# Scores of the next differential attention unit ahead of the value products of an older one

## The diff under test

On TensorE alone, the scores of a unit of group C with 512 keys are issued one step earlier, behind the transposes of that step and ahead of its value products and its other work. All other units keep their place, and so do VectorE and ScalarE.

```diff
+        ahead = lambda unit: unit["group"][0] == "C" and unit["subs"][0]["nk"] == 2 * S
+
         def pe_attention(pe, units, fill):
             ring, first = score_ring(units[0]), units[0]["s"][0]
+
+            def unit_scores(unit):
+                for n in range(len(unit["subs"][0]["qk"])):
+                    for s, sc in zip(unit["s"], unit["subs"]):
+                        if n == 0 and s - first >= ring:
+                            pe.wait_ge(*exp_ready.at(s - ring))
...
+                last.then_inc(*scores_ready.mark(unit["u"]))
+
             for i in range(len(units) + 3):
-                if i < len(units):
-                    unit = units[i]
...
-                    last.then_inc(*scores_ready.mark(unit["u"]))
+                if i < len(units) and not (i and ahead(units[i])):
+                    unit_scores(units[i])
                 pe_ada_turn_left(pe, i - 2)
                 if 2 <= i < len(units) + 2:
                     unit = units[i - 2]
...
                         last.then_inc(*probs_turned.mark(p["p"]))
+                if i + 1 < len(units) and ahead(units[i + 1]):
+                    unit_scores(units[i + 1])
                 if i >= 3 and units[i - 3]["now"]:
                     unit = units[i - 3]
```

More of the change, by code:

```diff
@@ L1363, in pe_wide_chunk @@
             pe.wait_ge(*(xn_ready.at(name) if c == last else xlo_ready.at((name, c))))
+        ahead = lambda unit: unit["group"][0] == "C" and unit["subs"][0]["nk"] == 2 * S
         def pe_attention(pe, units, fill):
             ring, first = score_ring(units[0]), units[0]["s"][0]
-            for i in range(len(units) + 3):
-                if i < len(units):
-                    unit = units[i]
[L1372 to L1383, removed]
-                    last.then_inc(*scores_ready.mark(unit["u"]))
@@ new lines, in unit_scores @@
+            def unit_scores(unit):
[3 more added lines that the diff above has]
+                            pe.wait_ge(*exp_ready.at(s - ring))
+                        q, k = sc["qk"][n]
+                        last = pe.matmul(score_bank(unit, s)[:, 0:sc["nk"]], q, k, start=n == 0,
+                                         stop=n == len(sc["qk"]) - 1)
+                for n in range(len(unit["subs"][0]["extra"])):
+                    for s, sc in zip(unit["s"], unit["subs"]):
+                        left, right, c0, width = sc["extra"][n]
+                        last = pe.matmul(score_bank(unit, s)[:, c0:c0 + width], left, right, start=False, stop=True,
+                                         skip_group_check=True)
+                last.then_inc(*scores_ready.mark(unit["u"]))
```

## What the kernel has to compute

```python
def diff_weights(q, k, v, lam):
    s = jnp.einsum('bqhmd,bkhmd->bhmqk', q, k).astype(jnp.float32) * (C_QK_DIM ** -0.5)
    p = jax.nn.softmax(s, axis=-1)
    w = (p[:, :, 0] - lam * p[:, :, 1]).astype(v.dtype)
    return jnp.einsum('bhqk,bkhd->bqhd', w, v)

def diff_attention_latent(q, k, v, kc, vc, lam):
...
    keys = jnp.concatenate([k, kc], axis=1)      # 256 latent + 256 context keys
    vals = jnp.concatenate([v, vc], axis=1)
    qb = jnp.moveaxis(q.reshape(b, nb, BLK, C_HEADS, 2, C_QK_DIM), 1, 0)
    o = lax.map(lambda qi: diff_weights(qi, keys, vals, lam), qb)
...
```

## The kernel as it stood

| what | value |
| --- | --- |
| median of 3 runs | 1543.21 us (1542.97 to 1545.77) |
| profiled execution, its own time | 1541.92 us |
| span of that execution | 1540.1 us |
| TensorE matmul busy | 1499.2 us, 97% |
| VectorE busy | 877.8 us, 57% |
| ScalarE busy | 710.6 us, 46% |
| scores, L1377, 256 matmuls | 61.5 us busy, 527 ns each |
| row maxima, L1453, 64 | 58.0 us busy; idle before them 59.8 us, of it 37.8 us until scores of L1377 |
| exponentials, L1434, 120 | 69.0 us busy; idle before them 18.9 us |
| chain that ended last | PE 88%, DVE 7%, ACT 3% |
| TensorE busy 660 to 680 us (layer 0) | 16.50 of 20 us |
| TensorE busy 1250 to 1270 us (layer 1) | 18.63 of 20 us |

### Its profile

How to read it: one execution, slowest core, us unless ns; L and a number is a source line. 1 busy time by engine, 2 the same in 40 slices (tenths; PEclk the granted TensorE clock), 3 DMA queues, 4 the chain that set the end, 5 groups by cost and what they waited for, 6 DMA issues and landing times.

```text
span 1540.1 us, 23658 instructions
## 1 busy us (share of the span) xinstructions
PE 1499.2 (97%) x9919; PEld 1269.2 (82%) x9919; DVE 877.8 (57%) x1261; ACT 710.6 (46%) x1075; POOL 132.5 (9%) x157
## 2 busy tenths in 40 slices
PE   8999999999999999989999999999999999999998
PEld 6888997878888888656778888888878966899998
DVE  5544566567778579777454332333247857655554
ACT  5445744356666354667233212221236457543434
POOL 3000100000000446202100000000002400000000
PEclk9999999999999999999999999999999999999999
DMA  9692358598888642802524232332363350555552
GB/s 313 211 285 83 110 176 288 185 297 284 283 289 272 105 147 86 267 5 24 161 68 132 83 109 88 104 94 91 95 199 123 110 164 1 165 192 180 178 177 69
DMA packets 228946, 242.30 MB, mean 157 GB/s; under 512 B 13096, under 2 KB 222472, under 8 KB 228712
## 3 DMA queue, kind: packets, MB, share of 16 engines
q1 hardware_dynamic: 226704, 238.19, 48.4%
q0 software_dynamic: 1600, 2.37, 1.7%
q10 hardware_dynamic: 536, 0.22, 0.1%
HBM read 239.71 MB, written 1.05 MB: 156 GB/s over the span
## 4 chain that ended last, share of the span: by engine, by line
PE 88%; DVE 7%; ACT 3%; DMA 1%; issue 1%; SPq 1%; DVEq 0%; ACTq 0%
PE bank L827 17%; PE bank L828 17%; PE bank L829 17%; PE score_banks L1377 3%; PE bank L1411 2%; PE bank L2078 2%; PE bank L2085 2%; PE bank L2081 2%; PE bank L1394 2%; PE score_banks L983 2%; PE bank L948 1%; DVE small L1453 1%; PE bank L949 1%; PE bank L950 1%; PE bank L983 1%; DVE w_lo L816 1%
## 5 line engine op out<-in xcount | busy, mean ns | idle before, releaser
L816 DVE TENSOR_TENSOR w_lo<-raw,w_hi 128x2048 fp32r<-128x2048 f32 (+1 forms) x143 | 324.6, 2270 | 231.3 <-ACT w_hi L804 230.6
L827 PE MATMUL bank<-xn_hi,w_hi 128*128 128x256 f32 (+1 forms) x1152 | 383.5, 333 | 2.1 <-DVE w_lo L816 1.1
L829 PE MATMUL bank<-xn_hi,w_lo 128*128 128x256 f32 (+1 forms) x1152 | 380.3, 330 | 0.0
L828 PE MATMUL bank<-xn_lo,w_hi 128*128 128x256 f32 (+1 forms) x1152 | 380.3, 330 | 0.0
L804 ACT ACTIVATE w_hi<-raw 128x2048 fp32r<-128x2048 f32 (+1 forms) x143 | 269.9, 1888 | 183.9 <-PE bank L829 76.8
L827 PEld LDWEIGHTS bank<-xn_hi,w_hi 128*128 128x128 f32 x1152 | 218.8, 190 | 26.0 <-issue 3.7
L829 PEld LDWEIGHTS bank<-xn_hi,w_lo 128*128 128x128 f32 x1152 | 218.8, 190 | 20.0
L828 PEld LDWEIGHTS bank<-xn_lo,w_hi 128*128 128x128 f32 x1152 | 218.9, 190 | 19.8
L827 PE MATMUL bank<-hid_hi,w_hi 128*128 128x256 f32 (+1 forms) x328 | 107.8, 329 | 0.6 <-DVE hid_lo L1142 0.6
L1925 DVE SCALAR_TENSOR_TENSOR xT<-bank,mod,xT 128x256 f32<-128x256 f32 x96 | 40.6, 478 | 117.0 <-PE bank L829 95.2
L828 PE MATMUL bank<-hid_lo,w_hi 128*128 128x256 f32 (+1 forms) x328 | 106.8, 326 | 0.0
(11 more groups left out here) (495 smaller groups left out, 2820.2 us busy)
## 6 DMA issues: line engine op xcount, KB each, us to landing
raw<-in_w_ada SPq DMA_DIRECT2D x48, 1024.0 KB, 5.4
raw<-in_w_in SPq DMA_DIRECT2D x30, 1024.0 KB, 7.6
raw<-in_w_gate SPq DMA_DIRECT2D x22, 1024.0 KB, 5.3
raw<-in_w_up SPq DMA_DIRECT2D x22, 1024.0 KB, 5.4
raw<-in_w_exp_down SPq DMA_DIRECT2D x16, 1024.0 KB, 5.1
raw<-in_w_down SPq DMA_DIRECT2D x16, 1024.0 KB, 5.2
raw<-in_w_out SPq DMA_DIRECT2D x12, 1024.0 KB, 7.1
raw<-in_w_exp_up SPq DMA_DIRECT2D x10, 1024.0 KB, 8.7
```

What stands on the lines that cost most here:

```text
L816: dve.tensor_tensor(w_lo[:, raw_slot[r], 0:k * cols], raw[:, raw_slot[r], 0:k * cols], high_half(name).bitcast(F32), ALU.subtract)\
L827: pe.matmul(o, s_hi, m_hi, start=i == 0, stop=False)
L828: pe.matmul(o, s_hi, m_lo, start=False, stop=False)
L829: last = pe.matmul(o, s_lo, m_hi, start=False, stop=i == n - 1)
```

## On the chip

The edit hardly moved the run time (+0.35%).

The kernel became slower: 1549.25 us median of 20 runs, 1544.51 us before in 20 runs beside them. The ratio is 1.0035, with a 95% interval of 1.0024 to 1.0047. The runs of either kernel spread over about 12 us, and most of that spread goes with the granted clock: over the 20 executions of the changed kernel the mean clock lies between 0.985 and 0.993, and a straight line through clock and span falls by 13 us for each 0.01 of clock (correlation 0.95).

The account below looks back on a forecast made before the run. TensorE close to full with VectorE closely behind, neither alone the limit; +0.3 to +1 us against perhaps 1 us from smaller waits meant almost nothing: 1543.4 us, range 1540.4 to 1546.0.

Parts of the forecast that it names:

- The mechanism of the loss: Both layers, at the convolution's norm: one more block of scores, 1.13 us, precedes the mean that VectorE waits for.
- the sum: Layer 0 +0.3 us, layer 1 +0.7 us with perhaps half absorbed: +0.3 to +1 us, against perhaps 1 us won.
- The maxima's idle time of 2.17 us: Row maxima behind sixteen value products of 1.98 us: their idle time waiting for scores should nearly vanish.
- about 1 us more from smaller waits: Perhaps 1 us won from smaller waits that the prediction had not added up, set against the +0.3 to +1 us.
- the 0.80 us that was counted: Layer 0, before the transposes at 679.84: TensorE's own idle time, counted as won.
- the 0.41 us: Layer 1, before the turn of the modulation sums: TensorE's own idle time, counted as won.
- The mean of the norm comes one block of scores later: Convolution's norm: a 1.13 us delay; layer 0 +0.3 us, layer 1 +0.7 us, VectorE absorbing perhaps half of the latter.
- its low stretch: 660 to 680 us, clock granted 0.91, costing some 3 us; losing it would give 1540 us.
- a new one came in layer 1: A new clock drop in layer 1, where scores wait for exponentials, would give 1546.5 us.
- the third unit's scores wait for the exponentials two units back: Layer 1: scores now wait for exponentials two units back, named as the place of a possible new clock drop; wait unsized.

## Review

### Why the prediction was wrong

The prediction said 1543.4 us, practically no change, with 1546.0 us as the upper end. The measured 1549.25 us lies above it, and the kernel is slower by 0.35%. The mechanism of the loss was named in the prediction, but its price was far too low, and the lower clock had no term in the sum.

**Main cause: the scores of the eighth differential unit stand ahead of the mean of the convolution's norm.** With those two blocks of scores alone put back, one in each layer, the ratio to the kernel before went from 1.0035 to 0.9971. With the third unit's scores of layer 1 at their old place in both kernels, putting the same two blocks back took it from 1.0027 to 0.9988. The mean is what VectorE needs next. Put behind one more block of scores it comes 1.50 us later in layer 1 (VectorE's centring starts 20.60 us into the stage instead of 19.10), and since VectorE's centring, maxima and combination are a chain that TensorE's next transposes wait for, the delay reaches TensorE as idle time: 0.57 us grew to 1.31 us in layer 1, and 0.64 to 1.84 us in layer 0 (0.63 in the kernel before).

**The other part of the price is the clock.** Over its runs the changed kernel was granted 0.9897 on average; the two other kernels that had both eighth units moved, one with the third unit's scores put back and one with its wait filled, 0.9890 and 0.9904. The kernel before was granted 0.9916 and 0.9921 in the two series that ran beside the experiments (for its 20 runs beside the changed kernel the clock is not known), and the two kernels with the eighth units put back 0.9949 and 0.9927. With the new order in one layer alone it was 0.9912 and 0.9918, close to the kernel before. So the lower average clock goes with the eighth unit's move. The changed kernel's runs cost 13 us for each 0.01 of clock and those of the kernel before 8 us; 0.0019 to 0.0024 less clock is then worth 1.5 to 3.1 us, a quarter to over a half of the 5.4 us that the ratio makes of 1544.5 us. This is worked out from averages, not isolated. That a lower clock has such a price is shown: the same order in layer 1 took 30.96 us at clock 1.00 and 34.07 us at 0.90.

Where the clock falls, and why, stays open. There are two levels, 1.2 and 2.4 GHz. In layer 0, behind the long idle time of 1.84 us at the norm, the sixteen moment matmuls took 3.57 and 3.58 us in two traces and 1.95 us, as at full clock, in two others; behind the short one of 0.64 us they took 1.95 us in all four. In layer 1 the clock never fell behind the 1.31 us at the norm. It fell at the start of the stage, in the changed kernel behind the third unit's wait of 1.12 us and in the two kernels without that wait, where the longest idle time up to there was 0.26 us. The Trainium skill, page "TensorE: Matmul & The Clock Gate", section "A second HAM failure mode: psum-queue depth-cycling", describes a kernel whose TensorE pauses often for very short times between groups of matmuls and swings between the two levels; the traces here agree, with stages at 0.90 to 0.95 in which the same work takes the time of either level: sixteen value products of the kernel before took 1.98 us at 674.05 us and 1.09 us at 689.15 us.

Point by point:

- *The maxima's idle time of 2.17 us behind sixteen value products nearly vanishes.* Half right: the maxima of that unit, the sixth, no longer wait, but those of the seventh now wait 1.57 us where they did not before. Over all row maxima the idle time grew from 59.8 to 65.3 us.
- *What is won by the order is only what TensorE itself idled, and about 1 us more from smaller waits.* Layer 0 and layer 1 differ. With only the eighth unit's scores kept at their old place, layer 0 is 1.8 us shorter at the same clock, more than the 0.80 us that was counted. In layer 1 the 0.41 us did not go: 0.22 us of it stayed, and with only the eighth unit kept the stage took 29.93 us at full clock against 29.77 us before.
- *The mean of the norm comes one block of scores later, 1.13 us, which makes layer 0 0.3 us and layer 1 0.7 us longer, VectorE absorbing perhaps half of the latter.* This is the step that failed, by its size. The mechanism was named, but the block took 1.57 us there, since its second half waits for an exponential, and the mean came 1.50 us later, of which about 0.5 us was absorbed. Layer 1 became 1.19 us longer at full clock, of which the eighth unit alone makes 1.03 us; the prediction had some 0.35 us for it. I subtracted an idle time early in the stage (0.80 and 0.41 us) from a delay late in it, as if they were interchangeable. The terms do not add up either: +0.3 to +1 us less 1 us of smaller waits is -0.7 to 0 us, while 1543.4 us stands 0.2 us above the 1543.21 us of the kernel before. Having work ready for VectorE sooner does not shorten a chain that starts with the mean.
- *The clock could give 3 us if its low stretch vanished, or cost 3 us if a new one came in layer 1.* The size of one such event was right (3.1 us in layer 1), but the sum had no term for it. The kernels with the eighth units moved were granted less clock on average, 0.9890 to 0.9904 against 0.9916 and 0.9921, and the prediction saw no such link.
- *In layer 1 the third unit's scores wait for the exponentials two units back.* The wait came, 1.12 us, but it is not the main cause: with the wait kept and only the eighth units put back the kernel was faster than before. It has a price of about 0.8 us, read where the fourth unit's scores start (6.57 us into the stage with the wait, 5.76 us without), but in both kernels without the wait the clock then fell and took more than that. Even with the wait the fourth unit starts earlier than in the kernel before (7.21 us).

Open: why the kernel with the eighth units put back gains as much as 0.29%, 4.5 us. Its average clock was 0.9949 against 0.9921 for the kernel before beside it, worth 2.2 to 3.6 us by the same two prices. Its stages are 0.2 us shorter in layer 0 and 0.2 us longer in layer 1 than in the profile before. Its clock is higher also outside them: in its profiled run the clock did not fall in the stretch behind layer 0's output projection, where it fell in the profile before (0.83 from 775 to 785 us), though the code there is the same. Open too is why the two layers changed alone gave 1.0005 and 1.0014, less in sum than the 1.0035 of both; their intervals are wide enough to allow it.

### What to carry to other kernels

When work is moved ahead on one engine, look at what it is now in front of, not only at who receives it earlier. Ahead of value products that nobody waited for it was worth something in one layer (1.8 us) and nothing in the other; ahead of a small matmul on which another engine's chain hangs, the same move cost more than all the others brought. Where the granted clock of a stage differs between two traces, compare stages at equal clock first (here layer 1 at 1.00 in both), and only then ask what the lower clock adds.

### What the runs showed of the hardware

- Idle times of TensorE of 1.1 to 1.8 us in stages that are about 90% busy were followed by the lower clock, but not each time: behind the same 1.12 us wait the layer 1 stage was granted 0.90 in one kernel and 1.00 in two others. The clock also fell behind shorter ones (0.54 us at 636 us in layer 0 of the changed kernel, 0.26 us in layer 1 of the two kernels without the long wait). One and the same kernel varied by 12 us over 20 runs, and its time followed the granted clock closely.
- The pair of score matmuls on 32 rows takes 1.13 us when both may start together and 1.79 us when the second starts 0.67 us later, because it waits for its own exponential, at full clock too. So the two overlap, and a reordering can take part of that overlap away. The Trainium skill, page "TensorEngine Tiling (Array Packing)", section "Overview", says that the array can be split into smaller tiles that work independently; these durations agree.
